# Attention over pairs of heads: a small staging tile for the decay of the queries, and a new order of copies and splits beside it

**Trace summary.** One profiled execution on the slowest core, in us unless ns is written; L12 is line 12 of the kernel. 1 busy time (PEld: TensorE's weight loads), 2 busy tenths in 40 slices (PEclk: granted clock), 3 DMA queues, 4 the chain that ended last, 5 costly groups with the idle time before them and its releaser, 6 DMA issues. The chain is left out here.

```text
span 1391.7 us, 24070 instructions
## 1 busy us (share of the span) xinstructions
PE 1164.0 (84%) x8068; PEld 815.3 (59%) x8068; DVE 689.4 (50%) x1867; ACT 427.6 (31%) x967; POOL 244.5 (18%) x366
## 2 busy tenths in 40 slices
PE   7999999879669988785886999999797699777760
PEld 5888899768535544342455667676585356434430
DVE  6677776664715422122642555656647254222127
ACT  5666666541112111011211444545511021111011
POOL 1222333301023222212100000000010222211123
PEclk9999999989779999898897999999897799999995
DMA  5222333191799999996601200010326999999965
GB/s 185 79 79 80 115 111 111 65 342 49 290 335 370 367 384 378 373 399 259 216 15 60 100 17 16 16 32 1 115 87 266 347 370 353 367 375 388 390 253 199
DMA packets 63201, 290.77 MB, mean 209 GB/s; under 512 B 13744, under 2 KB 24048, under 8 KB 46208
## 3 DMA queue, kind: packets, MB, share of 16 engines
q1 hardware_dynamic: 51232, 265.90, 51.8%
q0 software_dynamic: 10560, 18.90, 4.3%
q10 hardware_dynamic: 1312, 4.72, 0.8%
HBM read 275.91 MB, written 29.29 MB: 219 GB/s over the span
## 5 line engine op out<-in xcount | busy, mean ns | idle before, releaser
L1826 PE MATMUL psum<-w_gu,moe_xgT 128*64 128x256 f32 x1968 | 261.7, 411 | 69.2 <-DMA w_gu<-in_w_gate_up 55.6
L1826 PEld LDWEIGHTS psum<-w_gu,moe_xgT 128*64 128x64 f32 x1968 | 154.0, 146 | 160.9 <-issue 116.4
L1874 ACT ACTIVATE moe_silu<-psum 64x256 f32<-64x256 f32 x64 | 24.1, 377 | 338.5 <-PE psum L1826 292.9
L1899 DVE COPY moe_xgT<-psum 128x512 f32<-128x512 f32 x64 | 44.3, 692 | 165.4 <-PE psum L1816 164.5
L1773 POOL DMA_INDIRECT y_d<-mix,moe_slots x60 | 55.5, 925 | 363.5 <-DVE mix L1912 363.5
L203 PE MATMUL psum<-x_hi,ab_w_hi 128*128 128x288 f32 x384 | 115.6, 301 | 4.4 <-DVE ab_k_tok L954 3.3
L204 PE MATMUL psum<-x_lo,ab_w_hi 128*128 128x288 f32 x384 | 113.5, 296 | 0.0
L205 PE MATMUL psum<-x_hi,ab_w_lo 128*128 128x288 f32 x384 | 113.4, 295 | 0.0
L1907 DVE COPY moe_hidT<-psum 128x128 f32<-128x128 f32 x64 | 18.7, 292 | 142.1 <-PE psum L1834 140.6
L1843 PE MATMUL psum<-w_dn,moe_hidT 128*64 128x512 f32 x352 | 85.1, 604 | 2.2 <-issue 2.2
L1879 ACT ACTIVATE mix<-psum 64x512 f32<-64x512 f32 x64 | 37.6, 588 | 134.8 <-PE psum L1843 134.8
(11 more groups left out here) (321 smaller groups left out, 2200.8 us busy)
## 6 DMA issues: line engine op xcount, KB each, us to landing
w_gu<-in_w_gate_up SPq DMA_DIRECT2D x54, 2048.0 KB, 36.0
w_dn<-in_w_down SPq DMA_DIRECT2D x44, 1024.0 KB, 38.4
xT<-in_w_down SPq DMA_DIRECT2D x20, 1024.0 KB, 39.0
w_gu<-in_w_gate_up SPq DMA_DIRECT2D x10, 1536.0 KB, 40.3
w_gu<-in_w_out SPq DMA_DIRECT2D x4, 2048.0 KB, 9.8
combine_ys<-y_d SPq DMA_DIRECT2D x16, 512.0 KB, 7.7
xT<-in_w_gate_up SPq DMA_DIRECT2D x10, 512.0 KB, 41.3
xT<-cum_d SPq DMA_DIRECT2D x8, 544.0 KB, 6.7
```

Source lines behind the costliest of these rows:

```text
L1826: last = nc.tensor.matmul(gu(s)[h * CB:(h + 1) * CB, 0:EH], xgT[:, s, j, :], gate_up_tile(k.w_gu[n], j)[:, h * EH:(h + 1) * EH], start=(j ...
L1899: nc.vector.tensor_copy(xgT[:, s, :, :].rearrange("p j q -> p (j q)"), xtr(s)).then_inc(xgT_ready, 1)
```

**Starting point.**

| what | value |
|---|---|
| median of 3 runs | 1393.46 us (1392.11 to 1394.23) |
| the profiled execution | 1393.46 us, span 1391.7 us |
| TensorE matmuls busy | 84% of the span |
| VectorE, ScalarE, GpSimd busy | 50%, 31%, 18% |
| TensorE busy in 175 to 245 us (in the fox pairs) | 69.9 of 70 us, granted clock 1.00 |
| TensorE's waits from 20 to 66 us | 0.9 for ScalarE k_tok, 0.8 for VectorE k_tok, 0.7 for cum_tok, 0.7 for kT |
| TensorE's waits from 66 to 190 us | 2.5 for VectorE k_tok (3 times), 0.2 issue |
| VectorE's last copy of a result before the pair that starts near 236 us | starts at 235.62 us |
| split of a weight tile: high half on ScalarE, low half on VectorE | 1.06 us and 1.23 us (w_q, from 31.79 and 32.99 us) |
| low half of the keys on VectorE | 1.52 us for two (from 31.23 us) |

**Computes.**

```python
def fox_attend(q, k, v, cum_q, cum_k, pos_q, pos_k):
    s = jnp.einsum('bqhd,bkhd->bhqk', q, k).astype(jnp.float32) * (HEAD_DIM ** -0.5)
    decay = jnp.transpose(cum_q, (0, 2, 1))[..., :, None] - jnp.transpose(cum_k, (0, 2, 1))[..., None, :]
    visible = pos_k[None, :] <= pos_q[:, None]
    p = jax.nn.softmax(jnp.where(visible, s + decay, NEG_INF), axis=-1)
    return jnp.einsum('bhqk,bkhd->bqhd', p.astype(v.dtype), v)
...
def ab_project(h, w_in, b_f):
    z = h @ w_in
    ...
    logf = jax.nn.log_sigmoid(f_logit.astype(jnp.float32) + b_f.astype(jnp.float32))
    return fh(qa), fh(ka), fh(va), logf, sh(qb), sh(kb), sh(vb)
```

**Patch.** In a fox pair VectorE first copies the cumulative sums of the pair's two heads into a new tile cumq, and GpSimd reads its per-row operand there instead of in cum_tok, so that it waits for cumq_ready. Before the first pair TensorE waits for the copies of the turned sums ahead of all four scores, not between the second and the third. The keys of the first pair and the first weight split of the second follow k1, not kt. The copies of v0 and v1 trade engines. ScalarE does the exponent (or the sigmoids) of a later unit before the work beside it. The split of w_v moves one unit later on both engines, and the keys one unit later on VectorE.

```diff
--- before.py
+++ after.py
@@ -427,12 +427,13 @@
             k_tok = sb("k_tok", [P, NT, P])
             bias = sb("bias", [P, ROOM])
             rest = bias
+            cumq = sb("cumq", [P, 2, NT])
             zeros = sb("zeros", [P, T])
         if mla:
             names = ("zeroed projected proj_act proj_dve scores_ready scored probs_ready probsT_ready "
                      "probsT_used o_ready o_done dve_step rot_step roped evened")
         else:
-            names = ("zeroed hi0 hi1 hi2 lo0 lo1 lo2 kp_in kp_hi kp_lo q_hi_done q_twice k_hi_done k_lo_done vp_in0 vp_in1 cumk_in0 cumk_in1 projected proj_act proj_dve k_out v_out "
+            names = ("zeroed hi0 hi1 hi2 lo0 lo1 lo2 kp_in kp_hi kp_lo q_hi_done q_twice k_hi_done k_lo_done vp_in0 vp_in1 cumk_in0 cumk_in1 cumq_ready projected proj_act proj_dve k_out v_out "
                      "scores_ready scored bias_ready bias_step probs_ready probsT_ready probsT_used o_ready o_done "
                      "dve_step soft_ready masked beta_cut evened")
         s = {n: sem(n) for n in names.split()}
@@ -706,11 +707,9 @@
                     if step == "v1":
                         gates.turn(pe)
                 if not mla:
-                    scores(0, 0, 0)
-                    scores(0, 0, 1)
                     pe.wait_ge(gates.tok_e, 4)
-                    scores(0, 0, 2)
-                    scores(0, 0, 3)
+                    for u in range(LEAD):
+                        scores(0, 0, u)
                 each_pair(pe, pair)
 
 
@@ -748,7 +747,7 @@
                     if not mla and step == "q1":
                         split(0, 0, 2)
                         twice(0, 0)
-                    if not mla and step == "kt":
+                    if not mla and step == "k1":
                         keys(0, 0)
                         split(1, 1, 0)
 
@@ -790,7 +789,7 @@
                         last = {
                             "q0": q, "q1": q, "k0": lambda: None, "k1": lambda: None,
                             "kt": lambda: copy(k_tok[:, 0:4, :].rearrange("p t c -> p (t c)"), proj[:, 0:BANK]),
-                            "v0": lambda: None, "v1": lambda: copy(vT[:, at], halves[:, b, :]),
+                            "v0": lambda: copy(vT[:, at], halves[:, b, :]), "v1": lambda: None,
                             "vt": lambda: copy(v_all[par][:, 0:4, :].rearrange("p t c -> p (t c)"), proj[:, 0:BANK]),
                         }[step]()
                     if last is None:
@@ -863,12 +862,12 @@
                     copies(-1)
                     for u in range(UNITS):
                         turn_out(p, u)
-                        beside(p, par, u, at, split, split_past, twice, keys)
                         if u + LEAD - 1 < UNITS:
                             ahead(p, u + LEAD - 1)
+                        beside(p, par, u, at, split, split_past, twice, keys)
                         copies(u)
 
-                at = {"w_k": -1, "past": 0, "twice": 1, "w_v": 2, "keys": 5, "w_q": 7}
+                at = {"w_k": -1, "past": 0, "twice": 1, "w_v": 3, "keys": 5, "w_q": 7}
 
                 def gates_part():
                     gates.logs(act)
@@ -952,7 +951,7 @@
                         last = {
                             "q0": q, "q1": q, "k0": keys, "k1": keys,
                             "kt": lambda: v.tensor_copy(k_tok[0:NEW, 4, :], proj[0:NEW, BANK:BANK + P]),
-                            "v0": lambda: v.tensor_copy(vT[:, at], halves[:, b, :]), "v1": lambda: None,
+                            "v0": lambda: None, "v1": lambda: v.tensor_copy(vT[:, at], halves[:, b, :]),
                             "vt": lambda: v.tensor_copy(v_all[par][0:NEW, 8, :], proj[0:NEW, BANK:BANK + P]),
                         }[step]()
                     if last is None:
@@ -1028,6 +1027,14 @@
                         stick(p, 0)
                         stick(p, 1)
                     else:
+                        if kind == "fox":
+
+                            fox_p = p - SB_PAIRS
+                            if fox_p:
+                                hold(dve, passed, (s["bias_ready"], UNITS * fox_p))
+                            for h in range(2):
+                                last = v.tensor_copy(cumq[:, h, :].unsqueeze(2), k.cum_tok[:, :, bass.ds(2 * fox_p + h, 1)])
+                            last.then_inc(s["cumq_ready"], 1)
                         for u in range(LEAD - 1):
                             logits(p, u, kind)
                         even(p, 0)
@@ -1049,7 +1056,7 @@
                         copies(u)
                     finish(p, NT - 1, kind)
 
-                at = {"w_k": -1, "past": 1, "twice": None, "w_v": 3, "keys": 5, "w_q": 8}
+                at = {"w_k": -1, "past": 1, "twice": None, "w_v": 4, "keys": 6, "w_q": 8}
                 first_copies(split, copy_out, lambda p, par: None, keys, lambda: gates.sums(dve))
                 if not mla:
                     gates.copy_turned(dve)
@@ -1071,10 +1078,10 @@
                         n = UNITS * p + u
                         fox_p = p - SB_PAIRS
                         steps = Steps(pool, s["bias_step"], base=UNITS * fox_p + u, passed=passed)
-                        hold(pool, passed, *([(s[f"cumk_in{par}"], of_parity(32, fox_p, par)), (gates.tok_e, 4)] if u == 0 else []),
+                        hold(pool, passed, *([(s[f"cumk_in{par}"], of_parity(32, fox_p, par)), (s["cumq_ready"], fox_p + 1)] if u == 0 else []),
                              room_free(s["scored"], p, u), *([(s["dve_step"], UNITS * p)] if fox_p == 0 and u == 0 else []))
                         steps.then(pool.tensor_scalar(at_unit(bias, u)[0:rows], cumk[par][h][0:rows, lo:lo + width], -1.0,
-                                                      k.cum_tok[0:rows, t, 2 * fox_p + h:2 * fox_p + h + 1], ALU.mult, ALU.add))
+                                                      cumq[0:rows, h, t:t + 1], ALU.mult, ALU.add))
                         d = at_unit(bias, u)[0:rows, width - rows:width]
                         pool.affine_select(out=d, in_=d, compare_op=ALU.is_ge, fill=fills[NEG], base=0, pattern=[[-1, rows]],
                                            channel_multiplier=1).then_inc(s["bias_ready"], 1)
```

**Forecast.** TensorE was taken as the limit, waiting under 6 us up to about 256 us. Losses of 2.2 + 5.1 + 2.4 + 0.5 = 10.2 us, against a possible saving of 1 to 2 us, gave 1402.0 us, range 1397.0 to 1405.5.

**Outcome.** Change in run time: +1.5%.

The changed kernel takes 1413.16 us, the median of 4 runs (1412.54 to 1419.08), against 1393.85 us for the kernel before in the same comparison: a ratio of 1.0146 with a 95% interval of 1.0122 to 1.0170, 1.2 to 1.7% slower. The profiled execution took 1417.82 us, with a span of 1416.0 us.

The account below looks back on a forecast made before the run.

Parts of the forecast that it names:

- the first two causes: Fox pairs' late decay biases, 2.2 and 5.1 us lost, and the kernel's start, 2.4 and 0.5 us lost.
- the 1 to 2 us that the prediction set against its sum as a saving: Waits for k_tok, 3.3 us: later w_v splits, swapped v copies and ScalarE's earlier next-unit work may save 1 to 2 us.
- ScalarE's order: ScalarE's earlier work on the next unit, counted among changes that may together save 1 to 2 us of k_tok waits.
- The late biases of the fox pairs: Biases wait for cumq behind VectorE's last copy: 2.2 us lost in the last pair, 5.1 us in the three before.
- The start: Keys and a weight split ahead of the copy freeing v0's bank lose 2.4 us; scores waiting for cum_tok, 0.5 us.
- The later splits and keys, and the swap: Later w_v splits and swapped v copies, with ScalarE's earlier work, may save 1 to 2 us of k_tok waits.
- The loss did pass through to the end: After the attention: all work behind is started by its end, so the 10.2 us loss reaches the kernel's time.

**Why the prediction was wrong.**

The change made the kernel 1.46% slower (interval 1.22 to 1.70%), some 20 us, where the prediction gave 1402.0 us, 8.5 us more than before, with a range up to 1405.5 us. The direction and the first two causes were right; more than half of the loss was missed. In the profiled executions the loss in the attention of layer 0 was 4.6 us in the start (forecast 2.9), 4.8 us in the four sb pairs (forecast none), 11.35 us in the three fox pairs with projections (forecast 5.1) and 1.1 us in the last fox pair (forecast 2.2); and the 1 to 2 us that the prediction set against its sum as a saving did not come.

**The main cause** is that work was moved to places in the in-order lists of VectorE and ScalarE where something that TensorE needs comes late, in an attention stage in which TensorE had hardly waited (0.1 us in the 96 us of the three fox pairs with projections). Put alone into the kernel before, the four parts cost 0.59% (the cumq copies at the pair's start), 0.32% (the order of the start), 0.27% (ScalarE's order) and 0.37% (the later splits and keys with the swapped copies), each to within 0.2%. Together that is 1.55%, against 1.46% for the whole, so in total the parts account for the loss. By stretch they do not simply add: in the three fox pairs the parts sum to 9.35 us and the whole lost 11.35, in the last pair they sum to 4.74 us and the whole lost 1.07.

**The late biases of the fox pairs: the mechanism right, the sum near.** The prediction said that GpSimd would make the first three biases only behind VectorE's last copy of the pair before, and that this would show 1.7 us in each of three pairs and 2.2 us in the last, 7.3 us. The cumq tile alone cost 8.2 us (interval 5.6 to 10.9). Its three pairs lost 1.5 us each, 4.6 us in all. In the last pair the wait at the first turn grew from 2.8 to 4.6 us, with the cumq tile alone and with the whole change, but the stretch grew by 3.7 us in the one and by 1.07 us in the other. The difference goes with TensorE's clock, at half level for 13.7 us in the one and for 6.8 us in the other, as before the change; what sets that length is open. With the same tile and the same copies placed some 8 us earlier in VectorE's list for three of the four pairs, the kernel was level with the one before (ratio 1.0005, 0.9987 to 1.0023): it is the place that costs.

**The start: the waits right, the clock left out. This is a step that failed.** The prediction gave 2.4 us for the keys and the split ahead of the k_tok copy and 0.5 us for the four scores, and put nothing for the clock. The wait at v0 grew from 0.89 to 3.41 us, and the scores ended 0.5 us later. But behind a wait of 3.4 us the granted clock was 0.57 to 0.60 over four us, and v0 and v1 took 8.15 us and not 6.63. With the new start alone the start was 4.55 us longer and the kernel 0.32% slower.

**ScalarE's order: wrong sign. This is a step that failed.** The prediction counted ScalarE's earlier work on the next unit among what may save 1 to 2 us. Alone it cost 0.27%, 3.35 us in three fox pairs and 0.9 us in the last. The exponent of unit u + 3 waits for VectorE's logits; before, a split or copy filled that wait. Placed first, the exponent blocks them: in one pair of the changed kernel ScalarE idled 2.09 us, the copy of q and VectorE's work on it came late, and the pair's fourth turn waited 1.78 us. In the sb pairs, where ScalarE's sigmoids read TensorE's scores and no logits of VectorE, the same order cost nothing (131.31 us against 131.37). With the whole change the fourth turns waited 4.7 us in three pairs, against 2.8 us with ScalarE's order alone; which of the other parts adds the rest was not run.

**The later splits and keys, and the swap: wrong sign too, the third step that failed.** They were counted to save part of the 3.3 us of waits for k_tok. Those waits grew, from 0.83 to 1.25 us per sb pair, and the three fox pairs gained waits of 0.5 us. By the trace, the split of w_v (1.22 us), which had stood ahead of the copy of k1, now stands between it and the k_tok copy. And the transposes of v got a new wait of 0.77 us in each sb pair: the copy of v1 went to VectorE, and the keys (1.52 us) moved one unit nearer to it. Together these cost 0.37%, with 4.8 us in the sb pairs; the swap alone cost nothing that shows (ratio 1.0000, 0.9983 to 1.0018). The split and the keys were not run apart.

The loss did pass through to the end, as the prediction had it: of the 24.3 us between the profiled spans, 21.8 us arose in this attention, 0.7 us ahead of it and 1.8 us behind it.

**What to carry to other kernels.**

On an engine that runs its list in order, an item belongs where its operands are ready: move an item that must wait ahead of items that need not, and all of them wait. Before reordering, look at each item's own idle time in the timeline, since a split that fills time in which its engine would wait anyway is free there and can cost elsewhere: here a split of 1.22 us, moved by one unit, made TensorE wait 0.4 us more in each sb pair. Where TensorE is the limit, count a wait of several microseconds together with the slower matmuls behind it, as the wait of 3.4 us here brought 1.5 us more.

**What the runs showed of the hardware that was not expected.**

The clock's part was not in the sum. A stretch of four us with 0.59 us of matmuls was followed by four us at a mean granted clock of 0.60 (1.00 in the same steps before), which cost 1.5 us beside the 2.5 us of wait. The waits of 1.2 to 1.8 us in the fox pairs with projections left the clock at 1.00.

In the last fox pair, where TensorE waits once for 2.3 to 4.6 us and then several times for up to 1.2 us, the clock fell to half level in every kernel, but not for equally long, and the length did not follow the wait (one trace of each kernel, read in windows of 1 us):

| kernel | wait at the first turn, us | at half clock behind it, us | last pair, us |
|---|---|---|---|
| before | 2.80 | 6.8 | 19.61 |
| the whole change | 4.58 | 6.8 | 20.68 |
| the order of the start alone | 2.81 | 6.8 | 19.41 |
| the swapped copies alone | 2.80 | 6.8 | 19.84 |
| later splits and keys with the swap | 2.80 | 10.2 | 19.97 |
| ScalarE's order alone | 2.81 | 10.2 | 20.52 |
| the cumq tile, filled early | 2.28 | 10.2 | 20.39 |
| the cumq tile alone | 4.58 | 13.7 | 23.28 |

With the cumq tile alone the half level held through three windows of four us in which TensorE was busy for 2.48, 3.33 and 3.72 us. So a difference of 1 us or more in such a stretch can be the clock's, and is not by itself a sign of what the edit did there. Whether the length also varies from one execution of the same kernel to the next, these traces do not show.
